# Attention heads placed by half slabs within the gate projection

## The edit

The list `SCORED` gives each head the unit of the gates before which its scores are made: 1, 2, 4, 6, 7, 9, 11, 12, 14, 16, 18, 19. Its transposes come two units later and its values four units later, the last at unit 23. TensorE gets a hook between the two units of a slab. VectorE's two slabs of the gates are split ahead of the first head's multiplication, instead of behind it. ScalarE does one gate curve group (3 activations) ahead of the end of the gates, instead of three groups (9), and seven groups behind, instead of five.

```diff
         def stream_pe(pe, name, x, n, ..., inside=None):
...
                 for m in range(ph.parts):
+                    if inside is not None and m > 0:
+                        inside(j, m)
...
+        SCORED = [1 + 17 * h // 10 for h in range(HEADS)]
+
+        def heads_at(u, later):
+            return [h for h in range(HEADS) if SCORED[h] + later == u]
+
         def gates_pe(pe, x):
-            def between(j):
-                scores_pe(pe, j)
-                if j >= 1:
-                    turn_pe(pe, j - 1)
-                if j >= 2:
-                    values_pe(pe, j - 2)
-            stream_pe(pe, "in_gates", x, SEQ, between=between)
-            turn_pe(pe, HEADS - 1)
-            values_pe(pe, HEADS - 2)
-            values_pe(pe, HEADS - 1)
+            def beside(u):
+                for h in heads_at(u, 0):
+                    scores_pe(pe, h)
+                for h in heads_at(u, 2):
+                    turn_pe(pe, h)
+                for h in heads_at(u, 4):
+                    values_pe(pe, h)
+            stream_pe(pe, "in_gates", x, SEQ, between=lambda slab: beside(2 * slab), inside=lambda slab, part: beside(2 * slab + part))
...
         def gates_act(act):
-            def between(j):
-                if j >= 1:
-                    turn_act(act, j - 1)
-                if j >= 2:
-                    values_act(act, j - 2)
-                exp_act(act, j)
-                if j == 9:
+            def beside(un):
+                for h in heads_at(un.u, 2):
+                    turn_act(act, h)
+                for h in heads_at(un.u, 4):
+                    values_act(act, h)
+                for h in heads_at(un.u, 0):
+                    exp_act(act, h)
+                if un.u == 18:
                     split_branch_act(act, 0)
-                if j == 11:
+                if un.u == 21:
                     act.preload_act_table(ACT.Sigmoid)
+                if un.u == 22:
                     act.wait_ge(*S.at("att_act", "o7"))
                     split_branch_act(act, 1)
-                    phase_read(act, "in_gates", 22)
-                    for c in range(3):
-                        gate_curve(act, c)
-            each_product(act, "in_gates", 1, nothing, split="hi", between=between)
-            turn_act(act, HEADS - 1)
-            values_act(act, HEADS - 2)
-            values_act(act, HEADS - 1)
+                    phase_read(act, "in_gates", 20)
+                    gate_curve(act, 0)
+            each_product(act, "in_gates", 1, beside, split="hi", between=lambda slab: None)
             act.wait_ge(*S.at("att_act", f"o{HEADS - 1}"))
             split_branch_act(act, 2)
             phase_read(act, "in_gates")
-            for c in range(3, DB):
+            for c in range(1, DB):
                 gate_curve(act, c)
 
         def gates_dve(dve):
-            def between(j):
-                softmax_dve(dve, j)
-                if j == 9:
+            def body(un):
+                for h in heads_at(un.u, 0):
+                    softmax_dve(dve, h)
+                if un.u == 18:
                     split_branch_dve(dve, 0)
-            each_product(dve, "in_gates", 1, lambda un: (
-                un.ready(dve), un.free(dve.tensor_tensor(gat[...], un.bank()[:, 0:SEQ], scale2, ALU.mult))),
-                split="lo", between=between)
-            split_branch_dve(dve, 1)
+                if un.u == 23:
+                    split_branch_dve(dve, 1)
+                un.ready(dve)
+                un.free(dve.tensor_tensor(gat[...], un.bank()[:, 0:SEQ], scale2, ALU.mult))
+            each_product(dve, "in_gates", 1, body, split="lo", between=lambda slab: None)
             split_branch_dve(dve, 2)
...
-            heads_dve(dve, (0,))
             prepare(dve, "lo", "in_gates")
-            heads_dve(dve, (1, 2, 3))
+            heads_dve(dve, (0, 1, 2, 3))
             gates_dve(dve)
```

More of the change, by code:

```diff
@@ L391, in nothing, with stream_pe @@
             pass
-        def stream_pe(pe, name, x, n, between=None, lead=0, after_block=None, after_lead=None):
+        def stream_pe(pe, name, x, n, between=None, lead=0, after_block=None, after_lead=None, inside=None):
             ph = PLAN[name]
@@ L2408, in gates_act @@
             phase_read(act, "in_gates")
-            for c in range(3, DB):
+            for c in range(1, DB):
                 gate_curve(act, c)
         def gates_dve(dve):
-            def between(j):
-                softmax_dve(dve, j)
-                if j == 9:
+            def body(un):
+                for h in heads_at(un.u, 0):
+                    softmax_dve(dve, h)
+                if un.u == 18:
                     split_branch_dve(dve, 0)
-            each_product(dve, "in_gates", 1, lambda un: (
-                un.ready(dve), un.free(dve.tensor_tensor(gat[:, un.j // DB, un.j % DB, :], un.bank()[:, 0:SEQ], scale2, ALU.mult))),
-                split="lo", between=between)
-            split_branch_dve(dve, 1)
+                if un.u == 23:
+                    split_branch_dve(dve, 1)
+                un.ready(dve)
+                un.free(dve.tensor_tensor(gat[:, un.j // DB, un.j % DB, :], un.bank()[:, 0:SEQ], scale2, ALU.mult))
+            each_product(dve, "in_gates", 1, body, split="lo", between=lambda slab: None)
             split_branch_dve(dve, 2)
```

## The computation

```python
y_a = spatial_gating(u, v, ...)
y_b = mla(...)                 # 8 causal heads, softmax over 256 keys
y_c = memory_attention(...)    # 4 heads over 256 memory tokens
gates = jax.nn.sigmoid(z[..., COL_GATE:] + b_gate[l]).reshape(B, S, 3, 1024)
merged = gates[:, :, 0] * (y_a @ w_branch_a[l]) + gates[:, :, 1] * (y_b @ w_branch_b[l]) + gates[:, :, 2] * (y_c @ w_branch_c[l])
x = x + merged @ w_out[l]
```

## Where the time went without the edit

| | us |
|---|---|
| median of 3 runs | 1671.3 (1671.19 to 1677.66) |
| the profiled execution | 1669.95 |
| its span | 1668.1 |
| TensorE matmul busy | 1581.7 (95%) |
| VectorE busy | 1060.1 (64%) |
| ScalarE busy | 800.5 (48%) |
| chain that ended last, share of TensorE | 75% |

### One profiled run, no edit

The page is one execution under the profiler, slowest core; times in us unless marked ns, Lnnn a source line. Parts: engine busy times, 40 slices in busy tenths (PEclk is TensorE's granted clock), DMA queues, the critical chain, the costliest instruction groups (busy, mean ns, idle before and its releaser), DMA issues.

```text
span 1668.1 us, 33799 instructions
## 1 busy us (share of the span) xinstructions
PE 1581.7 (95%) x14011; PEld 1500.7 (90%) x14011; DVE 1060.1 (64%) x1530; ACT 800.5 (48%) x1202; POOL 384.3 (23%) x385
## 2 busy tenths in 40 slices
PE   6997799899999999999999999999999898899998
PEld 6896798699899998988999999999986798899998
DVE  6883355564688836655888567665654765666654
ACT  7772233454555545545655454444433346453432
POOL 0001544001156620003366317220000000312210
PEclk9996699999999999999999999999999999999999
DMA  7442230154344354632454555545633543545543
GB/s 270 152 147 79 65 80 15 52 206 151 123 172 178 135 177 148 218 127 76 152 178 157 184 192 200 199 147 185 231 114 111 194 139 101 179 150 190 193 158 127
DMA packets 42556, 252.33 MB, mean 151 GB/s; under 512 B 5632, under 2 KB 7792, under 8 KB 20432
## 3 DMA queue, kind: packets, MB, share of 16 engines
q1 hardware_dynamic: 38416, 233.20, 40.3%
q0 software_dynamic: 4032, 17.59, 3.8%
HBM read 249.60 MB, written 1.17 MB: 150 GB/s over the span
## 4 chain that ended last, share of the span: by engine, by line
PE 75%; DVE 9%; issue 8%; ACT 5%; DMA 2%; POOL 1%; SPq 0%; ACTq 0%; DVEq 0%; POOLq 0%
PE bank L422 20%; PE bank L424 20%; PE bank L423 20%; PE bank L1170 3%; DVE w_lo L297 3%; ACT w_hi L294 2%; DVE rs L577 1%; PE bank L624 1%; DVE work L829 1%; ACT work L2384 1%; PE bank L440 1%; DMA sq<-rows_scratch_q 1%; DVE mix L583 1%; PE bank L1338 0%; PE bank L441 0%
## 5 line engine op out<-in xcount | busy, mean ns | idle before, releaser
L422 PE MATMUL bank<-work_r,w_hi 128*128 128x256 f32 (+2 forms) x3248 | 925.5, 285 | 24.3 <-DVE w_lo L297 15.1
L423 PE MATMUL bank<-work_r,w_hi 128*128 128x256 f32 (+2 forms) x3248 | 918.7, 283 | 0.0
L424 PE MATMUL bank<-work_r,w_lo 128*128 128x256 f32 (+2 forms) x3248 | 918.5, 283 | 0.0
L297 DVE TENSOR_TENSOR w_lo<-ring,w_hi 128x2048 fp32r<-128x2048 f32 (+2 forms) x233 | 498.0, 2138 | 324.6 <-ACT w_hi L294 324.6
L422 PEld LDWEIGHTS bank<-work_r,w_hi 128*128 128x128 f32 x3248 | 617.7, 190 | 35.1 <-DVE w_lo L297 19.0
L294 ACT ACTIVATE w_hi<-ring 128x2048 fp32r<-128x2048 f32 (+2 forms) x233 | 408.3, 1754 | 451.8 <-PE bank L424 451.5
L423 PEld LDWEIGHTS bank<-work_r,w_hi 128*128 128x128 f32 x3248 | 617.1, 190 | 0.3
L424 PEld LDWEIGHTS bank<-work_r,w_lo 128*128 128x128 f32 x3248 | 617.2, 190 | 0.0
L1564 POOL TENSOR_TENSOR work<-work 128x272 f32<-128x272 f32 (+1 forms) x44 | 92.7, 2107 | 136.7 <-ACT work L1526 136.7
L533 POOL TENSOR_TENSOR sq<-sq 128x256 f32<-128x256 f32 (+2 forms) x36 | 57.5, 1598 | 250.8 <-ACT sq L511 249.9
L1552 DVE SCALAR_TENSOR_TENSOR work<-work,params_sb 128x272 f32<-128x272 f32 (+1 forms) x176 | 99.2, 604 | 5.2 <-DVE work L1552 0.3
(11 more groups left out here) (444 smaller groups left out, 1756.9 us busy)
## 6 DMA issues: line engine op xcount, KB each, us to landing
ring<-in_stream SPq DMA_DIRECT2D x166, 1024.0 KB, 4.8
ring<-in_stream SPq DMA_DIRECT2D x64, 704.0 KB, 4.1
ring<-in_stream SPq DMA_DIRECT2D x10, 768.0 KB, 4.3
work<-rows_scratch POOLq DMA_DIRECT2D x12, 512.0 KB, 4.7
work<-rows_scratch POOLq DMA_DIRECT2D x4, 544.0 KB, 6.0
work<-rows_scratch_o POOLq DMA_DIRECT2D x1, 2176.0 KB, 8.6
ring<-in_stream SPq DMA_DIRECT2D x3, 512.0 KB, 7.2
work<-rows_scratch_m POOLq DMA_DIRECT2D x1, 1088.0 KB, 8.9
```

What stands on the lines that cost most here:

```text
L297: eng.tensor_tensor(w_lo[:, slot, 0:size], raw_w, w_hi[:, slot, 0:size].bitcast(F32), ALU.subtract).then_inc(lo_done, 1)
L422: pe.matmul(out, w_hi[:, slot, at:at + P], hi, start=first, stop=False)
L423: pe.matmul(out, w_hi[:, slot, at:at + P], lo, start=False, stop=False)
L424: mm = pe.matmul(out, w_lo[:, slot, at:at + P], hi, start=False, stop=last)
```

## A guess before measuring

The prediction took TensorE to have no idle time once the heads run; 1.5 + 15 + 6 + 2.5 us lost against about 12 gained moved the third branch slab from 1426 to about 1439, giving 1684 us, range 1671 to 1698.

## Measured

Run time went up by 1.8%.

The change made the kernel slower: 1701.82 us median (1698.54 to 1704.86, 4 runs) against 1671.24 us (1670.51 to 1677.66, 4 runs), a ratio of 1.0179 with a 95% interval of 1.0151 to 1.0208. The forecast was 1684 us, the range 1671 to 1698: the direction was right, but the time lies above the range, and the forecast rise of 13 us is less than half of the 31 that came. The kernel before was timed again beside each later series of runs (1673.61 and 1672.09 us); a run is compared with the one beside it. The profiled execution took 1698.54 us, its span is 1696.7 us.

What follows compares the result with a forecast made beforehand.

Steps and rivals of the forecast that it cites:

- The waits: In the gates: TensorE waits near 3 us for each of five odd-unit heads, 15 in all; ScalarE's copies add about 6.
- the four parts of the way from scores to probabilities: Odd-unit heads: rest of the unit 2.8, w_hi 1.9, w_lo 2.2, softmax 3.2, about 10.5 us; TensorE wants them after 7.5.
- The start: Ahead of the gates: first gate product about 5 us earlier, the 2.77 us wait for the first head gone.
- the tail: End of the gates: the work of heads 10 and 11, with its 4.85 us wait behind three gate curves, goes.
- the lower clock: Behind the third branch slab's start: a lower clock after the new gaps could add time; no size given.
- The term for the curves: Behind the last gate: 21 curves instead of 15 stand ahead of the next split, costing 2.5 us.
- The strongest way to the other side: Waits hide behind one another, start and tail gains stay whole: near 1661 us; faster by over 0.5% had chance 0.12.

Runs made afterwards that it cites:

- the kernel without the waits: The kernel after, with the odd units' softmax, eviction, copies and exponentials ahead of the split on VectorE and ScalarE: 1669.65 us, ratio 0.9983.

## Afterwards

### Why the direction was right and the time was not

**The main cause** of the loss of 30 us is the order on the helping engines. The change puts the scores of five heads ahead of the second unit of a slab. At such a unit VectorE and ScalarE first split the weight slab after next, and that split can begin only when TensorE has finished this one. The softmax of the head and the copies that TensorE needs stood behind it. TensorE, which wants them two units later, idled nine times within the gates, 23.35 us in sum, where it had idled 0.5 us. With the work of these units put ahead of the split and nothing else changed the new kernel took 1669.65 us, against 1673.61 us of the kernel before beside it, and 2.92 us of those waits were left. With ScalarE's copies alone ahead of the split it took 1694.24 us, with the softmax chain alone 1676.14 us: about four fifths of the loss are the softmax, one fifth the copies.

**The waits were forecast well.** The forecast had near 3 us for each of five heads and 1 to 2 us for each of four copies, 15 and 6 us. The trace has 4.12, 2.79, 3.14, 4.02 and 3.07 us for the heads (17.1) and 1.93, 1.43, 1.73 and 1.12 for the copies (6.2), at those units. Two slips did not matter: the fifth head on an odd unit is head 6, not head 7, and the four parts of the way from scores to probabilities add up to 10.1 us, not 10.5.

**The start was forecast well.** An earlier first gate product by about 5 us: counted from the last memory value products it came after 6.7 us instead of 12.0. With VectorE's order at the start put back, in the kernel without the waits, it came 5.2 us later again. The whole stretch to the third branch slab grew by only 3.6 us there, since a later wait for the second head's probabilities then gives 2.2 us back.

**The step that failed is the sum over the gates.** The forecast lost 21 us of waits between the first and the last gate product, gained about 12 at the start and the tail, and left the rest of the work as it was. It so counted the tail's own matmuls as gained, and gave the lower clock nothing. These rows of TensorE bound the gates, the first two in the kernel before, the other two in the kernel after. The last product of the 24th unit is the one just ahead of the second and of the fourth row.

```profile
1315.97 0.58 PE L422 MATMUL bank<-work_r,w_hi 128*128 128x256 f32 x1 [1.28 <-DVE w_lo L297]
...
1406.96 0.60 PE L2309 MATMUL bank<-consts_sb,sq 128*128 128x128 f32 x4
...
1311.90 0.47 PE L424 MATMUL bank<-work_r,w_hi 128*128 128x256 f32 x1
...
1435.62 0.28 PE L424 MATMUL bank<-work_r,w_hi 128*128 128x256 f32 x1
```

The gates went from 91.0 to 123.7 us: 32.7 us more, not 21. The 11.7 us beyond the forecast are these:

- **Work that moved, about 4 us.** The heads' matmuls that had stood ahead of and behind the gates (0.9 us of first scores and 3 us of the last heads, part of them at the lower clock) did not vanish, they moved between the units, and the slabs are now cut in two by them. The kernel with the work ahead of the split has the same placement without most of the waits: with its waits taken off, its gates take 93.6 us against 90.5 in the kernel before, at 7 fewer slow matmuls. That is 3.8 us for the moved work and the cuts together, of which the cuts can be 1 us or so.
- **The clock, 2.8 us.** Behind the gaps 53 gate matmuls stand 0.21 us apart (1.2 GHz) instead of 0.11 (2.4 GHz); 25 did before. The forecast named a lower clock as possible and gave it nothing.
- **The waits, 2.1 us** above the forecast.
- **About 3 us more**, which only the kernel with the waits shows. 1.1 us of it are head 6's transposes and the values behind them, which take 2.3 us behind the wait of 4.02 us, where the same work takes 1.2 in the kernel before. The rest was not taken apart.

Behind the last gate the forecast had 7 us gained and 4 lost: 2.5 for the curves, and 1.5 that it does not explain. The trace has 17.0 us to the third branch slab instead of 19.3, so 2.3 us gained and not 3. Behind that slab it has 244.1 us instead of 241.9, where the forecast had no change. The first 24 products there, behind the last wait of 3.82 us, take 4.43 us instead of 2.90, some of them at the lower clock; the other 0.7 us is no more than eight traces scatter there (241.9 to 244.2 us). Together with the 1.2 us by which this execution came later to the stretch, 25.2 + 2.2 + 1.2 make the 28.6 us between the two spans.

**The term for the curves had the right size for the new order, and not for the kernel before.** The forecast charged 2.5 us for six gate curves more behind the last gate. Moved back ahead, in the kernel without the waits, they brought the third branch slab 2.4 us nearer to the last gate product (14.5 to 12.1 us), and the kernel took 1662.88 us against 1672.09 of the kernel before beside it. The stretch as a whole fell by 4.0 us, but the other 1.6 are luck: slow matmuls behind an early wait, ahead of any curve, that this execution did not have. The same curves moved in the kernel before changed nothing in the time (1673.13 against 1673.61 us), because there the copies of the last heads wait behind them: one wait fell from 4.85 to 2.46 us, and the next grew from 1.69 to 4.69. How much of the new kernel's own 30 us the curves are, with the waits still in it, was not measured.

**The strongest way to the other side,** that the waits hide behind one another and the time ends near 1661 us, 10 below the kernel before, did not come about in this kernel. The gains it counted on are real, and show as soon as the order is mended: 4.0 us below the kernel before with the order alone, within its noise, and 9.2 us with the curves back ahead as well, clear of it.

### What to carry to other kernels

Before a piece of work is moved to a finer grid, look at what stands ahead of it in each helper engine's own order at the new place: an instruction that waits for the main engine, here a split that waits for a slab's end, holds everything behind it, however short. Count the time from input to result through that order and compare it with the distance at which the main engine wants the result. And when a tail vanishes, book its busy part as moved and only its idle part as gained. When a stretch gets shorter, look at which part of it did: what lies ahead of the edit is not its effect.

### What the runs showed of the hardware that was not expected

The same gap does not bring the same clock. Behind a wait of 2.43 us ahead of the second head's transposes 15 matmuls ran 0.21 us apart in the kernel with the work of the odd units ahead of the split, with a granted clock of 0.89 in the window around it. None did in the kernel that differs from it only in the place of six gate curves 70 us later, with a granted clock of 1.00. The two rows are these windows, in this order:

```profile
1326.00:1342.00 16.00, 13.57 (x91) 12.11 (x91) 9.89 (x20) 6.67 (x15) 0.00 (x0) 0.89 0.38 133
...
1319.00:1335.00 16.00, 13.57 (x105) 12.11 (x104) 11.28 (x21) 7.65 (x18) 0.00 (x0) 1.00 0.40 133
```

In the kernel after, a wait of 4.12 us was followed by 16 such matmuls and one of 3.07 us by none, while behind the same 3.07 us, with ScalarE's copies alone put ahead of the split, 15 ran slow. Behind a wait of only 1.94 us ahead of a unit of branch products it was the other way round for the first two kernels: none in the first, 15 in the second. The Trainium skill, "TensorE: Matmul & The Clock Gate", section "What's actually happening", says of a kernel's start that the number of slow matmuls varies from run to run of the same kernel. The two kernels of the rows show the like in the middle of a kernel, 15 against none, and they are alike up to that point; no trace here repeats one kernel.

A second thing: the 24 matmuls of a unit that stands between two pieces of a head's work take up to 3.02 us, against 2.79 in a pair of units run through. Most of that is no cost: the four score matmuls ahead of such a unit take 0.47 us to the next start instead of 0.65.
